# Token mixing layers: heads issued in pairs on the array halves, convolution norm spread over steps, input residual on VectorE

## The diff under test

Index scores, attention scores and values take two heads per call: the matmuls of the heads on the lower and the upper half of the array alternate. The step tables hold pairs instead of heads. The convolution's taps are dealt out over steps 4 to 22 instead of 4 to 25, and its norm stands at steps 24, 26, 28 and 30 (its split at 32) instead of 28 to 32. The residual's scaling and shifting ahead of both token mixing layers goes from GpSimd to VectorE, at step 3; the one behind each feed-forward network stays on GpSimd.

```diff
-M_IDX_AT = {11 + hd: hd for hd in range(8)}
-M_TAPS = {**{t: 4 for t in range(4, 11)}, **{t: 2 for t in range(11, 21)}, **{t: 3 for t in range(21, 26)}}
+M_IDX_AT = {11 + 2 * p: p for p in range(4)}
+M_RESIDUAL = 3
+M_TAPS = {**{t: 5 for t in range(4, 11)}, **{t: 2 for t in range(11, 20)}, **{t: 3 for t in range(20, 23)}}
-M_CLN = 28
+M_CLN_AT = {24: 0, 26: 1, 28: 2, 30: 3}
+M_CLN_SPLIT = 32
-M_SCORES_AT = {32: 0, 33: 1, 35: 2, 36: 3, 38: 4, 39: 5, 41: 6, 42: 7}
-M_SCALE_AT = {s + 1: hd for s, hd in M_SCORES_AT.items()}
-M_TURN_AT = {s + 2: hd for s, hd in M_SCORES_AT.items()}
-M_VALUES_AT = {s + 3: hd for s, hd in M_SCORES_AT.items()}
+M_SCORES_AT = {32: 0, 35: 1, 38: 2, 41: 3}
+M_SCALE_AT = {s + 1: p for s, p in M_SCORES_AT.items()}
+M_TURN_AT = {s + 2 + e: 2 * p + e for s, p in M_SCORES_AT.items() for e in range(2)}
+M_VALUES_AT = {s + 4: p for s, p in M_SCORES_AT.items()}
...
-                def index_scores(hd):
+                def index_scores(p):
-                    pe.wait_ge(rot_ready, rot0 + 2 + hd // 4)
-                    s = open_item(4 + hd % 4)
-                    a = HD * (hd % 2)
+                    pe.wait_ge(rot_ready, rot0 + 2 + p // 2)
+                    mine = [open_item(4 + 2 * (p % 2) + e) for e in range(2)]
                     for tt in range(NT):
-                        mm = nc.tensor.matmul(banks[s.bank][:, tt * T:(tt + 1) * T],
-                                              qiT[a:a + HD, hd // 2, tt * P:(tt + 1) * P], kidT[a:a + HD, :],
-                                              start=True, stop=True)
-                    close(mm, s)
+                        for e, s in enumerate(mine):
+                            a = HD * e
+                            mm = nc.tensor.matmul(banks[s.bank][:, tt * T:(tt + 1) * T], qiT[a:a + HD, p, tt * P:(tt + 1) * P],
+                                                  kidT[a:a + HD, :], start=True, stop=True)
+                            if tt:
+                                close(mm, s)
...
-                def scores(hd):
+                def scores(p):
...
+                        for e in range(2):
+                            a = HD * e
+                            mm = nc.tensor.matmul(banks[4 + e][:, tt * T:(tt + 1) * T], qD[a:a + HD, p, tt * P:(tt + 1) * P],
+                                                  kdT[a:a + HD, (e + p // 2) % 2, :], start=True, stop=True)
...
-                def values(hd):
+                def values(p):
...
                     for kt in range(NT):
-                        mm = nc.tensor.matmul(banks[7][a:a + HD, c0:c0 + T], vD[:, kt, kv:kv + HD],
-                                              expoMT[hd % 2][:, kt * T:(kt + 1) * T], start=(kt == 0), stop=(kt == NT - 1))
+                        for e in range(2):
+                            mm = nc.tensor.matmul(banks[7][HD * e:HD * e + HD, c0:c0 + T], vD[:, kt, kv:kv + HD],
+                                                  expoMT[e][:, kt * T:(kt + 1) * T], start=(kt == 0), stop=(kt == NT - 1))
...
             for kind, arg in phases():
-                if kind == "ln" and arg[0] != "ln1_g_2":
-                    residual(arg, "sq", 48 if arg[0] == "ln_in_g_2" else 48 + 32 * (arg[2] // KT + 1))
...
                 for t_ in range(2 * len(M_UNITS)):
                     n, half = t_ // 2, t_ % 2
+                    if t_ == M_RESIDUAL:
+                        dve.wait_ge(gains_landed["sq"], 48 + 32 * l)
+                        g, b = (gains["sq"][:, z, :].unsqueeze(1).to_broadcast([P, NT, D]) for z in range(2))
+                        link(v_.tensor_tensor(x_t[:], x_t[:], g, ALU.mult))
+                        v_.tensor_tensor(x_t[:], x_t[:], b, ALU.add).then_inc(residual_ready, 1)
...
                     if t_ in M_IDX_AT:
-                        accumulate(M_IDX_AT[t_])
+                        accumulate(2 * M_IDX_AT[t_])
+                        accumulate(2 * M_IDX_AT[t_] + 1)
...
-                    if t_ in M_SCORES_AT:
-                        mask_scores(M_SCORES_AT[t_])
-                    if t_ in M_SCALE_AT:
-                        normalise(M_SCALE_AT[t_])
+                    for e in range(2):
+                        if t_ in M_SCORES_AT:
+                            mask_scores(2 * M_SCORES_AT[t_] + e)
+                        if t_ in M_SCALE_AT:
+                            normalise(2 * M_SCALE_AT[t_] + e)
```

More of the change, by code:

```diff
@@ L1184, in mix @@
                     loads[kind] = deep_loads(name, l, 0)
-                def index_scores(hd):
-                    pe.wait_ge(rot_ready, rot0 + 2 + hd // 4)
-                    s = open_item(4 + hd % 4)
-                    a = HD * (hd % 2)
+                def index_scores(p):
+                    pe.wait_ge(rot_ready, rot0 + 2 + p // 2)
+                    mine = [open_item(4 + 2 * (p % 2) + e) for e in range(2)]
                     for tt in range(NT):
-                        mm = nc.tensor.matmul(banks[s.bank][:, tt * T:(tt + 1) * T],
-                                              qiT[a:a + HD, hd // 2, tt * P:(tt + 1) * P], kidT[a:a + HD, :],
-                                              start=True, stop=True)
-                    close(mm, s)
-                    idx.append(s)
+                        for e, s in enumerate(mine):
[4 more added lines that the diff above has]
+                                close(mm, s)
+                    idx.extend(mine)
                 def pool_weights():
@@ L1227, in conv_norm @@
                     cln.append(x)
-                def scores(hd):
+                def scores(p):
                     pe.wait_ge(rot_ready, rot0 + 6)
-                    a = HD * (hd % 2)
-                    S[hd] = open_item(4 + hd % 2)
+                    for e in range(2):
+                        S[2 * p + e] = open_item(4 + e)
                     for tt in range(NT):
-                        mm = nc.tensor.matmul(banks[S[hd].bank][:, tt * T:(tt + 1) * T], qD[a:a + HD, hd // 2, tt * P:(tt + 1) * P],
-                                              kdT[a:a + HD, (hd + hd // 4) % 2, :], start=True, stop=True)
-                    close(mm, S[hd])
+                        for e in range(2):
+                            a = HD * e
+                            mm = nc.tensor.matmul(banks[4 + e][:, tt * T:(tt + 1) * T], qD[a:a + HD, p, tt * P:(tt + 1) * P],
+                                                  kdT[a:a + HD, (e + p // 2) % 2, :], start=True, stop=True)
+                            if tt:
+                                close(mm, S[2 * p + e])
                 def turn(hd):
@@ L1245, in turn @@
                     close(mm, TT[hd])
-                def values(hd):
-                    if hd % 4 == 0:
+                def values(p):
+                    if p % 2 == 0:
                         O.append(open_item(7))
                         pe.wait_ge(bank_free[it["v"].bank], it["v"].free)
-                    o = O[hd // 4]
-                    pe.wait_ge(bank_free[6], TT[hd].free)
-                    a, c0, kv = HD * (hd % 2), hd // 2 % 2 * T, hd // 4 * HD
+                    pe.wait_ge(bank_free[6], TT[2 * p + 1].free)
+                    c0, kv = p % 2 * T, p // 2 * HD
                     for kt in range(NT):
-                        mm = nc.tensor.matmul(banks[7][a:a + HD, c0:c0 + T], vD[:, kt, kv:kv + HD],
-                                              expoMT[hd % 2][:, kt * T:(kt + 1) * T], start=(kt == 0), stop=(kt == NT - 1))
-                    close(mm, *([o] if hd % 4 == 3 else []))
-                    TT[hd].used = n_done[0]
+                        for e in range(2):
+                            mm = nc.tensor.matmul(banks[7][HD * e:HD * e + HD, c0:c0 + T], vD[:, kt, kv:kv + HD],
+                                                  expoMT[e][:, kt * T:(kt + 1) * T], start=(kt == 0), stop=(kt == NT - 1))
+                    close(mm, *([O[p // 2]] if p % 2 else []))
+                    for e in range(2):
+                        TT[2 * p + e].used = n_done[0]
                 def between(t):
@@ L1271, in between @@
                         pool_weights()
-                    if t in range(M_CLN, M_CLN + 4):
-                        conv_norm(t - M_CLN)
+                    if t in M_CLN_AT:
+                        conv_norm(M_CLN_AT[t])
                     if t in M_SCORES_AT:
@@ L1461, in split_hidden, with residual @@
                 step(0, slice(21 * T, 22 * T), 21)
[L1463 to L1470, removed]
+            def residual(l):
+                pool.wait_ge(pe_done, items["ln1_g_2", "ln1_b_2", KT * l][3].done)
+                pool.wait_ge(gains_landed["Z"], 32 * (l + 1))
+                g, b = (gains["Z"][:, z, :].unsqueeze(1).to_broadcast([P, NT, D]) for z in range(2))
                 gp.tensor_tensor(x_t[:], x_t[:], g, ALU.mult).then_inc(residual_scaled, 1)
-                n_residual[0] += 1
-                pool.wait_ge(residual_scaled, n_residual[0])
+                pool.wait_ge(residual_scaled, l + 1)
```

(39 more changed lines are left out.)

## The program it belongs to

```python
def token_mix(h, ...):
    z = h @ w_in + b_in
    u_pool, u_conv, q, k, v, qi, ki, wi, gates = split_cols(z, IN_SIZES)
    ...                                                  # rope on q, k, qi, ki
    y_pool = pool_mixer(u_pool, pool_w, pool_scale) @ w_pool_out
    y_conv = conformer_conv(u_conv, conv_dw_w, conv_dw_b, conv_ln_g, conv_ln_b, w_conv_out)
    y_attn = dsa_attention(q, k, v, qi, ki, wi) @ w_attn_out
    g = jax.nn.sigmoid(gates.astype(jnp.float32)).reshape(B, L, N_BRANCH, D_MODEL)
    merged = g[:, :, 0] * y_pool + g[:, :, 1] * y_conv + g[:, :, 2] * y_attn
    return merged @ w_o

def conformer_conv(u, dw_w, dw_b, ln_g, ln_b, w_pw):
    a, gate = jnp.split(u, 2, axis=-1)
    h = causal_dwconv(a * jax.nn.sigmoid(gate), dw_w, dw_b)      # 31 taps, 256 channels
    return jax.nn.silu(layer_norm(h, ln_g, ln_b)) @ w_pw

def dsa_attention(q, k, v, q_idx, k_idx, w_idx):                 # in blocks of queries
    logits = jnp.einsum('bqhd,bsd->bqsh', qib, k_idx_f)          # index heads
    score = jnp.einsum('bqsh,bqh->bqs', jax.nn.relu(logits), wib)
    _, idx = lax.top_k(jnp.where(causal, score, -jnp.inf), topk) # 64 keys of each query
    ...                                                          # softmax over these keys, values

def second_block(...):
    h = layer_norm(x, ln_in_g, ln_in_b)
    for l in range(DEPTH_2):
        mix = token_mix(h, ...)
        h = layer_norm(DEEPNORM_ALPHA * h + mix, ln1_g[l], ln1_b[l])
        ffn = conv_ffn(h, ...)
        h = layer_norm(DEEPNORM_ALPHA * h + ffn, ln2_g[l], ln2_b[l])
    return h
```

## Where the time went without the edit

| what | value |
|---|---|
| median of 3 runs | 2332.61 us |
| profiled execution, own time | 2334.43 us |
| profiled execution, span | 2332.6 us |
| granted TensorE clock, mean | 0.974 |
| PE busy | 2238.1 us (96%) |
| PEld busy | 2119.5 us (91%) |
| DVE busy | 1560.9 us (67%) |
| ACT busy | 1131.7 us (49%) |
| POOL busy | 244.2 us (10%) |
| chain that ended last, by engine | PE 80%, DVE 13%, ACT 4% |
| low part of a weight unit on VectorE (L2079), 128x2048, 343 times | 2339 ns mean |

### One profiled run, no edit

One profiled execution on the slowest core, in us unless ns is written; L12 is line 12 of the kernel. 1 busy time (PEld: TensorE's weight loads), 2 busy tenths in 40 slices (PEclk: granted clock), 3 DMA queues, 4 the chain that ended last, 5 costly groups with the idle time before them and its releaser, 6 DMA issues.

```text
span 2332.6 us, 43073 instructions
## 1 busy us (share of the span) xinstructions
PE 2238.1 (96%) x17246; PEld 2119.5 (91%) x17246; DVE 1560.9 (67%) x2157; ACT 1131.7 (49%) x1453; POOL 244.2 (10%) x334
## 2 busy tenths in 40 slices
PE   8999998999999999999998999899999989999998
PEld 7899998799999999999998998788889968888996
DVE  6865547556456777555596554797677768958775
ACT  5554345543345555443465333445455434455553
POOL 0011100021000000111110220100002310000121
PEclk9999999999999999999999999899999999999999
DMA  6357542356544444465544675344366634436663
GB/s 203 127 147 195 183 153 97 91 157 186 190 153 158 145 156 152 129 193 184 172 148 127 162 210 194 96 145 141 123 186 186 209 120 143 144 126 176 191 205 108
DMA packets 432656, 367.92 MB, mean 158 GB/s; under 512 B 20732, under 2 KB 404352, under 8 KB 432520
## 3 DMA queue, kind: packets, MB, share of 16 engines
q1 hardware_dynamic: 430744, 364.56, 50.9%
q0 software_dynamic: 1264, 0.71, 0.1%
q10 hardware_dynamic: 512, 0.72, 0.1%
HBM read 364.89 MB, written 1.05 MB: 157 GB/s over the span
## 4 chain that ended last, share of the span: by engine, by line
PE 80%; DVE 13%; ACT 4%; issue 2%; DMA 0%; SPq 0%; ACTq 0%; DVEq 0%
PE bank L527 72%; DVE weights_lo L2079 3%; PE bank L558 1%; ACT weights_hi L1544 1%; DVE Z L2673 1%; DVE h_lo L2602 1%; PE bank L1235 1%; PE bank L1069 1%; PE bank L1101 1%; PE bank L823 1%; PE bank L1082 1%; PE bank L847 1%; DVE Z L2653 0%; DVE hT L2755 0%; DVE Q L2269 0%
## 5 line engine op out<-in xcount | busy, mean ns | idle before, releaser
L2079 DVE TENSOR_TENSOR weights_lo<-weights,weights_hi 128x2048 fp32r<-128x2048 f32 x343 | 801.5, 2339 | 415.7 <-ACT weights_hi L1544 413.8
L527 PE MATMUL bank<-h_hi,weights_hi 128*128 128x256 f32 x3520 | 1011.0, 287 | 26.0 <-DVE h_lo L2602 16.2
L527 PE MATMUL bank<-h_lo,weights_hi 128*128 128x256 f32 x3520 | 995.0, 283 | 0.0
L527 PE MATMUL bank<-h_hi,weights_lo 128*128 128x256 f32 x3520 | 994.7, 283 | 0.0
L1544 ACT CAST weights_hi<-weights 128x2048 fp32r<-128x2048 f32 x343 | 654.1, 1908 | 499.5 <-PE bank L527 490.9
L527 PEld LDWEIGHTS bank<-h_hi,weights_hi 128*128 128x128 f32 x3520 | 675.6, 192 | 46.4 <-issue 28.9
L527 PEld LDWEIGHTS bank<-h_lo,weights_hi 128*128 128x128 f32 x3520 | 675.8, 192 | 1.1 <-issue 1.0
L527 PEld LDWEIGHTS bank<-h_hi,weights_lo 128*128 128x128 f32 x3520 | 674.6, 192 | 0.0
L1451 POOL CAST hid_hi<-hT 128x256 f32 (+1 forms) x132 | 52.4, 397 | 1519.5 <-DVE hT L2533 1101.9
L527 PE MATMUL bank<-hid_hi,weights_hi 128*128 (+1 forms) x528 | 147.3, 279 | 0.0
L527 PE MATMUL bank<-hid_lo,weights_hi 128*128 (+1 forms) x528 | 147.3, 279 | 0.0
(11 more groups left out here) (361 smaller groups left out, 2987.3 us busy)
## 6 DMA issues: line engine op xcount, KB each, us to landing
weights<-in_f_w_gu SPq DMA_DIRECT2D x176, 512.0 KB, 5.0
weights<-in_f_w_out SPq DMA_DIRECT2D x88, 512.0 KB, 4.3
weights<-in_w_up SPq DMA_DIRECT2D x88, 512.0 KB, 5.0
weights<-in_w_in SPq DMA_DIRECT2D x82, 512.0 KB, 4.6
weights<-in_c_w_qkv SPq DMA_DIRECT2D x72, 512.0 KB, 4.4
weights<-in_a_w_qkv SPq DMA_DIRECT2D x48, 512.0 KB, 4.6
weights<-in_w_down SPq DMA_DIRECT2D x44, 512.0 KB, 4.1
weights<-in_a_w_o SPq DMA_DIRECT2D x16, 512.0 KB, 4.2
```

The lines of the kernel that those rows point to most:

```text
L527: mm = nc.tensor.matmul(out, x, y, start=(first and n == 0), stop=(last and n == 2), skip_group_check=True)
L2079: v_.tensor_tensor(w_lo[slot][:], raw[slot][:], w_hi[slot][:].bitcast(F32), ALU.subtract).then_inc(lo_ready, 1)
```

## Measured

Change in run time: -1.4%.

The changed kernel takes 2301.22 us (median of 4 runs, 2299.61 to 2303.23) against 2331.43 us (4 runs of the kernel before beside it): a ratio of 0.9861, with a 95% interval from 0.9849 to 0.9874. The forecast was 2302 us. The profiled execution took 2300.32 us, its span 2298.0 us.

The account below looks back on a forecast made before the run. Three limits follow in each mixing layer: VectorE held up by GpSimd, then VectorE as much as TensorE, then TensorE. 6.5 + 6.5 + 2.5 - 0.5 = 15 us a layer, both 30: 2332.6 - 30 is about 2302, between 2288 and 2318.

Parts of the forecast that it names:

- The head of a layer: Head of each mixing layer: moving the residual off GpSimd ends VectorE's hold-up, 6.5 us gained of 7.6 us lost.
- Attention scores and values: Attention, where TensorE is nearly always busy: a pair of heads costs what one does, 6.5 of about 9 us counted.
- Index heads: Before attention, where VectorE limits as much as TensorE: pairing saves TensorE about 4.5 us a layer, 2.5 us counted.
- The residual on VectorE: Two added passes at about 2.3 us each, falling into VectorE's wait for the gated convolution input: 0.5 us cost a layer.
- The convolution norm: Norm of the convolution in the mixing layers: moving it earlier neither adds nor removes work, so it was given nothing.

## Afterwards

### Why the prediction was right, and where its terms were off

The forecast was 2302 us and the kernel takes 2301.2. Two causes carry the gain of some 15.5 us in each of the two mixing layers, and both were named ahead. A third expected gain came out at nothing, and the residual cost more than forecast; the two causes were larger than forecast by about as much, and that the total came within 1 us is luck. Beside the kernels told below, the kernel before took 2333.6 us, 2 us more than beside the changed kernel.

**The head of a layer: forecast 6.5 us, measured 8.1.** The head runs from the norm's first transpose to GpSimd's product that gates the convolution's input. The forecast read two VectorE subtractions of over 4 us beside GpSimd's two passes over the residual as VectorE held up by GpSimd. That is shown. With the passes moved to VectorE behind the head the subtractions take 0.41 us and the head goes from 26.5 to 18.4 us. With the residual alone put back on GpSimd, all else as changed, they take 4.60 and 4.28 us, each ends with a GpSimd pass, the head is back at 26.0 us and the kernel takes 2312.8 us. With it on GpSimd a little later, beside the convolution's taps, a weight subtraction takes 6.26 us instead of 2.29, the first two taps 5.00 us instead of 0.73, and the kernel takes 2316.7 us. The Trainium skill, SBUF — State Buffer, Who interferes with whom, says that the one pair of SBUF ports which VectorE and GpSimd share is an exclusive lock, that a VectorE instruction with two inputs in SBUF contends for it with a GpSimd instruction that reads SBUF, and that the order of issue decides who blocks; the trace agrees: in that last kernel a weight subtraction that began at 1910.74 us ended 2.15 us after the GpSimd pass that ended at 1914.85 us, and the next pass, from 1914.93 us, took 6.52 us instead of 4.58. The forecast counted 6.5 of the 7.6 us that the two subtractions had lost, because a cold TensorE would then set the pace; this discount was too large. At nearly equal granted clock (0.80 and 0.81, second layer) the head became 7.3 us shorter, close to all of it; in the first layer, where the clock also rose from 0.64 to 0.78, 9.0 us.

**Attention scores and values: forecast 6.5 us, measured 8.7 and net 7.2.** The forecast took a pair of heads to cost TensorE what one head costs, from paired scores in an earlier layer. It does: eight records take 1.13 us, as four did. From the first score to the last value TensorE is the limit (busy 59.1 of 59.8 us before), and that stretch goes from 59.8 to 51.1 us. With these heads issued one by one again the stretch is back at 59.8 us and the kernel takes 2314.0 us. The stretch behind it gives back 1.2 to 1.5 us, which the forecast did not have. The trace places 0.7 us of it in both layers: the last value now ends while ScalarE still works on gates, so that its split of the values, on the chain to the next unit, starts 0.87 us after the last value instead of 0.17. With heads one by one it is 0.17 us again. In the first layer the chain also has a landing of the next network's weights (6.03 us) that the kernel before does not have there; whether that takes the rest is open.

**Index heads: forecast 2.5 us, measured nothing beside the residual on VectorE.** This is the step that failed. In the stretch between the head and the first attention score (the middle) VectorE was busy 94 us of 100, and the forecast still let a part of TensorE's saving through. With the index heads one by one again, the middle takes 103.4 us instead of 103.6, and the kernel 2297.8 us (0.9859 of the kernel before, with pairs 0.9861). With VectorE full, TensorE only waits longer for it when its own work shrinks.

**The residual on VectorE: forecast 0.5 us, measured 2.7.** The forecast put its two passes, at 2.3 us each, into a gap of VectorE ahead of the first convolution taps. The gap is there, but it is 3.2 us long (it ends with ScalarE's high part of the next weight unit), and the passes take 2.28 and 3.27 us, the second beside GpSimd's product, so they delay the taps. Cutting them to a sliver, and moving them to GpSimd, both shorten the middle by 2.7 us a layer, near the 5.55 - 3.2 = 2.3 us by which the passes overrun the gap.

**The convolution norm: forecast nothing, measured nothing.** With the taps and the norm in their old steps the kernel takes 2298.8 us (0.9855 of the kernel before, as changed 0.9861). The middle went from 103.5 us before the change to 100.9 us when only the residual is put back on GpSimd: index pairs, taps and norm together gain 2.6 us there while VectorE is free of the residual. The traces place most of it: before, VectorE stood idle 2.2 us at one sum of index scores (2.3 in the first layer) and 2.3 us in the norm; with the residual back on GpSimd it has no wait at the index scores, and 1.7 and 1.9 us in the norm. So the forecast for the index pairs may hold without the residual on VectorE. Whether the pairs or the taps, dealt out earlier, took that wait away was not tried apart and stays open.

Sum a layer: 8.1 + 8.7 - 1.2 - 0.1 = 15.5 us, against 6.5 + 6.5 + 2.5 - 0.5 = 15 us. The head and attention with its tail gave 2.6 us more than forecast, the middle 2.1 us less. The mechanisms of the two large terms were right; that the misses made up for each other was luck.

### What to carry to other kernels

A VectorE instruction that takes ten times its usual duration, as the subtractions here did with 4.1 to 4.6 us for 0.41, can be waiting inside itself, and the profile books that as busy: look for a GpSimd instruction that ends when it ends, and move that work to where VectorE needs nothing, or to VectorE itself, where 5.55 us of its own passes cost 2.7 us of the path and the collision had cost 8.1. Pair half-array matmuls where TensorE sets the time; where VectorE did, the same pairing bought nothing here. Price a change stretch by stretch between fixed events, and give nothing for a saving on an engine that waits in that stretch, unless the engine it waits for also waits for that work.

### What the runs showed of the hardware beyond expectation

- The hold-up goes both ways. GpSimd's product that gates the convolution takes 1.30 us in the kernel before and 1.88 us in the changed one, where it meets VectorE's residual passes, and the second of these takes 3.27 us where the first takes 2.28. With the passes cut to a sliver the product takes 1.30 us again.
- A normalising step of VectorE that reads its tensor from PSUM (hT, 0.53 us) ran at its usual length while GpSimd's pass went on, right between two subtractions that stood still for over 4 us. The first two taps, which take one tensor from SBUF (Z) and scalars, did stand still beside such a pass: 5.00 us instead of 0.73.
- The head of the second layer took 18.33 us in one kernel at a granted clock of 0.81, and 16.55 us in two others, whose head has the same instructions, at 1.00; VectorE is busy 14.01 us in all three. So a layer's head moves by 1.8 us with the granted clock, and a gain of that size in a head needs the clock beside it.
